# Half of the value products between the delta rule's cumulated gates and their transposes, row copies on two engines

**Profiler page.** How to read it: one execution, slowest core, us unless ns; L and a number is a source line. 1 busy time by engine, 2 the same in 40 slices (tenths; PEclk the granted TensorE clock), 3 DMA queues, 4 the chain that set the end, 5 groups by cost and what they waited for, 6 DMA issues and landing times.

```text
span 1691.6 us, 24574 instructions
## 1 busy us (share of the span) xinstructions
PE 1653.0 (98%) x9478; PEld 1441.1 (85%) x9478; DVE 1244.4 (74%) x1214; ACT 988.3 (58%) x1069; POOL 106.9 (6%) x97
## 2 busy tenths in 40 slices
PE   7999999999899999999999999999999999999998
PEld 6868999898778888888888888888879999979997
DVE  5985545565478898898889898889878468575554
ACT  4245343455357777878777877778765341344443
POOL 1010000000036000000000000002110000000000
PEclk9999999999999999999999999999999899999999
DMA  9405454453059898999989898989975200054450
GB/s 333 151 4 229 181 198 174 150 200 150 24 206 383 335 418 353 399 368 386 423 331 422 333 417 334 420 360 393 373 295 199 100 1 1 1 186 177 185 199 25
DMA packets 53175, 415.17 MB, mean 245 GB/s; under 512 B 6312, under 2 KB 6736, under 8 KB 11888
## 3 DMA queue, kind: packets, MB, share of 16 engines
q1 hardware_dynamic: 49872, 403.65, 61.0%
q0 software_dynamic: 3232, 10.53, 2.0%
HBM read 405.74 MB, written 8.42 MB: 245 GB/s over the span
## 4 chain that ended last, share of the span: by engine, by line
PE 88%; DVE 8%; issue 1%; ACT 1%; DMA 1%; DVEq 0%; SPq 0%; ACTq 0%
PE ps L2013 25%; PE ps L2015 25%; PE ps L2014 25%; DVE big L1789 2%; DVE f L1789 2%; PE ps L2525 2%; PE ps L2349 1%; PE ps L2513 1%; PE ps L2087 1%; DMA ring<-in_ws 1%; PE ps L2101 0%; PE ps L2071 0%; PE ps L2340 0%; PE ps L2459 0%; PE ps L1998 0%
## 5 line engine op out<-in xcount | busy, mean ns | idle before, releaser
L1041 DVE TENSOR_TENSOR wl<-raw,wh 128x2048 fp32r<-128x2048 f32 x194 | 444.2, 2293 | 60.4 <-ACT wh L1036 57.2
L2013 PE MATMUL ps<-wh,f_r 128*128 128x512 f32 (+1 forms) x1216 | 465.3, 383 | 2.0 <-DVE f_r L1755 1.7
L2014 PE MATMUL ps<-wl,f_r 128*128 128x512 f32 (+1 forms) x1216 | 459.8, 378 | 0.0
L2015 PE MATMUL ps<-wh,f_r 128*128 128x512 f32 (+1 forms) x1152 | 435.5, 378 | 0.0
L1036 ACT ACTIVATE wh<-raw 128x2048 fp32r<-128x2048 f32 x192 | 368.3, 1918 | 97.1 <-PE ps L2015 55.0
L2013 PEld LDWEIGHTS ps<-wh,f_r 128*128 128x128 f32 x1216 | 228.8, 188 | 45.1 <-DVE f_r L1755 1.9
L2014 PEld LDWEIGHTS ps<-wl,f_r 128*128 128x128 f32 x1216 | 228.9, 188 | 41.2
L2015 PEld LDWEIGHTS ps<-wh,f_r 128*128 128x128 f32 x1152 | 216.6, 188 | 40.8
L2013 PE MATMUL ps<-ht_t_r,wh 128*128 128x256 f32 x832 | 237.6, 286 | 1.3 <-DVE h_t_r L796 1.0
L2014 PE MATMUL ps<-h_t_r,wh 128*128 128x256 f32 x832 | 236.5, 284 | 0.0
L2015 PE MATMUL ps<-ht_t_r,wl 128*128 128x256 f32 x832 | 236.4, 284 | 0.0
(11 more groups left out here) (444 smaller groups left out, 2169.2 us busy)
## 6 DMA issues: line engine op xcount, KB each, us to landing
raw<-in_ws SPq DMA_DIRECT2D x195, 1024.0 KB, 11.4
raw<-in_ws SPq DMA_DIRECT2D x49, 2048.0 KB, 7.8
big<-in_ws SPq DMA_DIRECT2D x48, 1024.0 KB, 11.1
f<-in_ws SPq DMA_DIRECT2D x24, 1024.0 KB, 10.6
ring<-in_ws SPq DMA_DIRECT2D x4, 2048.0 KB, 17.5
items<-big SPq DMA_DIRECT2D x8, 512.0 KB, 13.7
gb<-in_gains SPq DMA_DIRECT2D x5, 512.0 KB, 14.5
ring<-in_ws SPq DMA_DIRECT2D x2, 1024.0 KB, 13.6
```

The source lines that it names most:

```text
L1041: nc.vector.tensor_tensor(half_of(wl, h % SPLIT), ring_half(h % HALVES), half_of(wh, h % SPLIT).bitcast(F32), ALU.subtract).then_inc(S("sp ...
L2013: first = nc.tensor.matmul(bank, xh, h, start=start, stop=False)
L2014: nc.tensor.matmul(bank, xh, l, start=False, stop=False)
L2015: return first, nc.tensor.matmul(bank, xl, h, start=False, stop=stop)
```

**Timings so far.**

| what | before |
|---|---|
| median of 3 runs | 1693.77 us (1692.76 to 1696.62) |
| profiled execution: its own time | 1693.42 us |
| profiled execution: its span | 1691.6 us |
| TensorE busy | 1653.0 us, 98% |
| VectorE busy | 1244.4 us, 74% |
| ScalarE busy | 988.3 us, 58% |
| chain that ended last | TensorE 88%, VectorE 8% |

**Reference program.**

```python
proj = jnp.einsum('bsd,dc->bsc', h, w_in[l])
att_q, att_k, att_v, gdn_qkv, gdn_z, gdn_a, gdn_b = jnp.split(proj, split_points, axis=-1)
o_att = moba_attention(att_q, att_k, att_v, rel_bias)      # heads split off
# gated delta rule
qkv = causal_depthwise_conv_silu(gdn_qkv, conv_w)
q, k, v = jnp.split(qkv, 3, axis=-1)
q = l2_normalize(q.reshape(B, S, H, dh)) * (dh ** -0.5)
k = l2_normalize(k.reshape(B, S, H, dh))
beta = jax.nn.sigmoid(b)
g = -jnp.exp(A_log) * jax.nn.softplus(a + dt_bias)
g_cum = jnp.cumsum(to_chunks(g), axis=-1)
```

**Change tried.** One of the two calls of `tokens` for the values now stands between `gcum` and the transposes `gT`; the other stays behind the `tm` tiles. Of the six copies of `tm`, ScalarE takes three, (0, 0), (0, 2) and (1, 2), behind its exponentials, and VectorE the other three; VectorE waits for tile (0, 0) before it squares and for a tile (tt, 2) where it reads it. The plan of banks follows the new order: the two `v2` banks come ahead of `gT`, tiles (1, 1) and (1, 2) go into the banks of `gcum` and `gT`, and the plan goes on from the bank of tile (0, 0).

```diff
@@ -286,12 +286,14 @@
         for n in range(2):
             post.add(("k2", n))
         post.add(("gcum",))
-        post.add(("gT",))
-        for tt in range(TT):
-            for j in range(3):
-                post.add(("tm", tt, j))
         for tt in range(TT):
             post.add(("v2", tt))
+        post.add(("gT",))
+        for tt, j in ((0, 0), (0, 1), (0, 2), (1, 0)):
+            post.add(("tm", tt, j))
+        post.add_at(("tm", 1, 1), post.at[("gcum",)][0])
+        post.add_at(("tm", 1, 2), post.at[("gT",)][0])
+        post.next = post.at[("tm", 0, 0)][0]
         plan_attention(post, 1, GH)
         for tt in range(TT):
             for q in range(2):
@@ -1074,6 +1076,9 @@
                 nc.scalar.activation(ss[:, 4 + tt:5 + tt], ss[:, 9 + 2 * tt:10 + 2 * tt], ACT.Sqrt,
                                      bias=ss[:, 8 + 2 * tt:9 + 2 * tt]).then_inc(S("post_root"), 1)
 
+        def by_scalar(tt, j):
+            return j == 2 or (tt, j) == (0, 0)
+
         def delta_act(act, ch):
 
             act.wait_ge(S("pad"), 6)
@@ -1118,6 +1123,12 @@
             nc.scalar.activation(EGL, TMP[4], ACT.Exp).then_inc(S("eg"), 1)
             nc.scalar.activation(GLAST, GLAST, ACT.Exp).then_inc(S("eg"), 1)
 
+            for tt in range(TT):
+                for j in range(3):
+                    if by_scalar(tt, j):
+                        bank = filled(act, post, ("tm", tt, j))
+                        ins = nc.scalar.activation(TM[:, tt, j, :], bank[:, :], ACT.Copy)
+                        let_go(post, ("tm", tt, j), ins)
             table_for(act, ACT.Sqrt)
             act.wait_ge(S("l2_ready"), 1)
             nc.scalar.activation(SC2, SC2, ACT.Sqrt).then_inc(S("l2_root"), 1)
@@ -1574,11 +1585,15 @@
 
             for tt in range(TT):
                 for j in range(3):
+                    if by_scalar(tt, j):
+                        continue
                     bank = filled(dve, post, ("tm", tt, j))
                     ins = nc.vector.tensor_copy(TM[:, tt, j, :], bank[:, :])
                     s, k = let_go(post, ("tm", tt, j), ins)
                     dve.wait_ge(s, k)
 
+            b, k = post.at[("tm", 0, 0)]
+            dve.wait_ge(post.free[b], k + 1)
             for j in range(2):
                 ch(nc.vector.tensor_tensor(SQQ, TM[:, :, j, :], TM[:, :, j, :], ALU.mult))
                 ch(nc.vector.tensor_reduce(SC2[:, j], heads(SQQ), AX, ALU.add))
@@ -1614,6 +1629,8 @@
                 ch(mul(by_dim(QD[:, tt, :]), qn, EG))
             else:
                 ch.go(mul(VR[:, tt, :, DH:2 * DH], kb, EG))
+                b, k = post.at[("tm", tt, 2)]
+                dve.wait_ge(post.free[b], k + 1)
                 ch(mul(VR[:, tt, :, 0:DH], by_dim(TM[:, tt, 2, :]), BETA))
                 dve.sem_inc(S("tm_ready"), 1)
 
@@ -2424,10 +2441,13 @@
                     if j == 0 and tt == 0:
                         pay(ins)
             closed(post, ("gcum",), ins)
+            tokens(post, [("v2", tt) for tt in range(TT)], HT1, 0, True, False)
             pe.wait_ge(S("gcum_ready"), 1)
             bank = opened(pe, post, ("gT",))
             for tt in range(TT):
-                nc.tensor.transpose(bank[0:GH, tt * P:(tt + 1) * P], GC[:, tt, :], ident)
+                ins = nc.tensor.transpose(bank[0:GH, tt * P:(tt + 1) * P], GC[:, tt, :], ident)
+                if tt == 0:
+                    pay(ins)
             for c in range(4):
                 last = (c % 2) * CHUNK + CHUNK - 1
                 ins = nc.tensor.matmul(bank[:, SEQ + c * GH:SEQ + (c + 1) * GH], ident[:, last:last + 1].to_broadcast([P, P]),
@@ -2440,8 +2460,7 @@
                     for c in range(4):
                         ins = nc.tensor.transpose(bank[:, c * P:(c + 1) * P], GF[:, 4 * j + c, tt * P:(tt + 1) * P], ident)
                     closed(post, ("tm", tt, j), ins)
-            for k in range(2):
-                tokens(post, [("v2", tt) for tt in range(TT)], HT1, 4 * k, k == 0, k == 1)
+            tokens(post, [("v2", tt) for tt in range(TT)], HT1, 4, False, True)
             for name in (("q2", 0), ("q2", 1), ("k2", 1)):
                 b, k = post.at[name]
                 pe.wait_ge(post.free[b], k + 1)
```

**Effect.** About level: a run takes 0.22% less time than it did.

The changed kernel takes 1689.61 us (median of 19 runs, 1687.49 to 1691.96) where the kernel before, run beside it, takes 1693.45 us (19 runs, 1688.74 to 1698.84). The ratio is 0.9978 with a 95% interval of 0.9969 to 0.9986: 3.8 us less, and between 2.4 and 5.2 by the interval. The forecast was 1692.4 us, which is 1.4 us under the 1693.8 it started from, with a range from 1690.6 to 1694.4; the kernel gained more than that range holds.

A forecast was written before the change was run, and what follows sets the result against it. The prediction took VectorE's chain of norms and value copies to lead from attention on: 1693.8 us, less 1.7 kept of TensorE's 2.4 gain, plus 0.3 for the bank collision, about 1692.4; range 1690.6 to 1694.4.

The forecast's parts named there:

- half of the value products covers the pause: Behind the gates' cumulated sums, about 5.6 us of products fill TensorE's 2.41 us gap; attention reached at about 1355.1, not 1357.55.
- VectorE then ends last: At attention's first maximum, VectorE finishes at about 1357.3 instead of 1359.06, keeping 1.7 of TensorE's 2.4 us gain.
- what stands against a larger gain: Ahead of attention, VectorE's norms last 6.12 us from near 1349.8 to 1355.9, then two value copies take 0.69 us each.
- TensorE wins nothing but its waiting: Between cumulated sums and attention, no work of TensorE goes away; only its 2.41 us of waiting do.
- the transposes end 3.2 us later than before: Ahead of the norms, the transposed rows end near 1349.5 instead of 1346.3, as they stand behind the half.
- the copies given to ScalarE save little: At the transposed row tiles, moving copies to ScalarE saves little itself, as TensorE paces them; no size given.
- let the gain pass through to the end: From attention on, VectorE leads, and the 1.7 us gain should reach the kernel's end.
- The collision of banks in the last MLP: First product takes the bank its norm's first transposes just used: 0.3 us allowed; 1696.0 at worst; over 0.2% slower, chance 0.08.

**Why the prediction was wrong.**

The main cause of the gain is that TensorE no longer idles behind the cumulated sums, and that its clock therefore no longer falls to half ahead of the transposes. In the kernel before, TensorE waited 2.41 us for VectorE, and the granted clock was 0.50 in the 5 us of row transposes behind it, which is the lower of its two levels, 1.2 GHz. In the changed kernel there is no wait and the clock is 1.00, 2.4 GHz; the same 24 transposes take 2.82 us where they took 5.36. With constants multiplied in the pause and nothing else changed, the transposes took 2.82 us as well, and attention's first maximum on VectorE came 3.21 us earlier by the profiles (22.78 to 19.57 us from the first product of the sums); the time fell with a ratio of 0.998 (95% interval 0.9968 to 0.9992). With a pause of 2.59 us put back into the changed kernel the clock fell again, and the time was that of before within its uncertainty (ratio 0.9997, 0.9984 to 1.001). All distances below are from the first product of the sums.

Right: half of the value products covers the pause, its weights and its banks are ready, and TensorE does not wait for it. Right: VectorE then ends last. In the changed kernel its norms take 6.12 us as forecast, and it goes from them through the two value copies to the first maximum without a wait, while attention's first product had started 2.74 us before that maximum. This chain was named as what stands against a larger gain; its length was right, but it began earlier than forecast.

Wrong, and the step that failed: the prediction held that TensorE wins nothing but its waiting, and so let the row transposes keep the 5.01 us of the profile before. It took a spacing of 0.209 us per transpose (5.01 / 24) for a property of the transposes; it was a property of the low clock, and at the full clock the spacing is 0.107 us (2.57 / 24). So it had the transposes end 3.2 us later than before, and the norms begin 2.3 us later. The transposes ended at 9.98 us, where they had ended at 10.02, and the norms began at 10.92 us, where they had begun at 11.20. The Trainium skill, in TensorE: Matmul & The Clock Gate, Back-to-back issue gap, has products follow each other at nearly twice the pace at the higher clock; the ratio of the two spacings here, 1.95, agrees. The same page of the Trainium skill, in Why this matters for your kernels, advises against longer idling between bursts of products, as that brings the lower clock back; here already pauses of 2.41, 2.42 and 2.59 us, shorter than those it warns of, were each followed by a clock of 0.50 for all or part of the row transposes.

The sign was in the profile before: 0.50 in the stretch of the transposes, behind a stretch at 1.00. The prediction passed over it, as it passed over the one 8 in the page's row of granted clocks, which otherwise holds only 9s: it is the slice from 1311 to 1353 us. (Part of that 8 comes from the slice's first 5 us, where the clock was 0.50 as well, in products ahead of the change.)

Wrong from the same root: that the copies given to ScalarE save little, as TensorE paces them. At the low clock that holds: with these copies alone the first maximum came 0.47 us earlier, and the kernel took 1693.22 us against 1693.66, a ratio of 0.9993 (0.9979 to 1.0007). At the full clock TensorE makes a tile in 0.43 us and VectorE needs 0.72 us for a copy (4.32 / 6). With the half moved but all copies on VectorE the first maximum stood at 20.26 us and the time was 1692.54 us; with the copies shared it stands at 18.28. So they are worth 1.98 us by the profiles, but only once the clock is up. The move alone is even 0.69 us behind the constants in the pause (20.26 against 19.57), as it puts the transposes, and with them VectorE's chain, 2.9 us later.

The sum at the first maximum, from one profile of each kernel: the filled pause at full clock gives 3.21 us, real work in the place of the constants takes 0.69 back because VectorE then ends last, the shared copies give 1.98; together 4.50. The medians differ by 3.84. The prediction let the gain pass through to the end. It did as far as the products of the output projection behind the delta rule, where the changed kernel was still 4.17 us ahead. Behind them it was 2.61 ahead, and 2.42 at the end of the span, for there the clock fell in the changed kernel's profile and not in that of before, each behind the same wait of 0.51 us. These are the two stretches, the changed kernel first (length, busy time of TensorE, its weight loads, VectorE, ScalarE and GpSimd, each with its instructions, then the granted clock, DMA share and GB/s):

```profile
1469.00:1473.00 4.00, 3.54 (x9) 2.88 (x10) 3.35 (x6) 1.26 (x3) 0.00 (x0) 0.57 0.00 0
1476.00:1480.00 4.00, 3.99 (x18) 3.29 (x19) 3.35 (x5) 0.80 (x3) 0.00 (x0) 1.00 0.00 0
```

Up to their next wait for VectorE these products took 15.3 us in four of the seven profiles (the changed kernel, the one with all copies on VectorE, the one with the pause put back, and the kernel before with its pause filled to its length) and 13.7 in the other three. How often that happens in either kernel is not shown, so 4.50 us cannot be carried over to the time one to one. The collision of banks in the last MLP, for which 0.3 us were set aside, is there and costs TensorE one wait of 0.50 us, and the lead is 0.40 smaller behind it:

```profile
PE ps L2030 <- DVEq L802: 0.5, 1, 0.5
```

(waits of TensorE in the changed kernel: who waited for whom, total, times, longest). The 3.84 us of the medians lie between the 4.50 at the first maximum and the 2.42 at the end of the profiled spans, and how they divide beyond that stays open.

**What to carry to other kernels.**

Before pricing the work behind an idle stretch of TensorE, read the granted clock of just that work: if it stands at the lower level, closing the idle stretch can also halve the time of what follows, as it did here (5.36 to 2.82 us), and an engine that kept pace with the slow transposes may then be the one to relieve. A few products of constants, no longer than the pause, tell cheaply how much of a pause's cost is clock. Two parts of a change can each look small and be worth more together: at the first maximum the moved products alone gave 2.52 us, the shared copies alone 0.47, both 4.50. So a part that seems useless is worth another trial behind the other.

**What was not expected of the hardware.**

Behind a pause of 2.41 us the clock was halved in the kernel before. How long it then stayed low differed: through all of the row transposes there, which took 5.36 us, and for part of them with the copies alone (4.72 us) and with the pause put back (4.19 us). When all copies stayed on VectorE, a wait of 3.65 us inside attention was followed by a mean clock of 0.64 over the next 4.8 us.

The clock also varies where nothing was changed. Ahead of the change it falls in both profiles during the narrow products of the gates (16 columns), though TensorE is busy without a gap, and it rises again in the wide products behind them; over the 10 us from 1310 its mean was 0.69 in the profile before and 0.88 in the changed kernel's. The first product of the sums started anywhere from 1330.26 to 1339.45 us in the seven profiles of before, after and the five variants, 9.2 us apart. One profiled span is therefore no measure of a change of this size, and the output projection above, 15.3 us or 13.7 with the same products, says the same: the kernel with the pause put back had a span of 1687.3 us in its profile, near the changed kernel's 1686.8, and a median of 1693.22.
